# A one-core decoder block with 32 experts: the expert loop's work in another order

## The edit

- **Bias first.** The bias opens the sums. `esel` has 64 rows now, and `bgu` has the gate biases in rows 0 to 31 and the up biases in rows 32 to 63, so each of the four matmuls contracts over 32 rows instead of 128. Two DMAs of 131 KB fill `bgu` where one of 262 KB did, and its clearing is dropped. `esel` is made one expert ahead, from a small table `one_hot`.
- **Gate sums end first.** In the fourth chunk all gate matmuls come ahead of the up matmuls, and a new semaphore `gate_t` lets DVE clip gate while PE still sums up.
- **Halves.** Clip of up, product, transposes and the copy to `actT` go in two halves of 256 columns. DVE multiplies gate and sigmoid first, so that one instruction per half is left behind the up sums.
- **Gather split, transposes in the sums' banks.** 24 gather matmuls come ahead of each half's transposes. The halves go to banks 0 and 1, whose sums DVE has read by then, so the wait for ACT's copy of bank 3 goes.
- **Weighted sum deferred.** The weighted sum of an expert stands behind the first chunk of the next expert, and that of the last expert behind the loop. `gT` and `yS` are zeroed ahead of the loop for the first round.
- **Releases.** The slot of the fourth chunk is released by `gu_t`, and that of the last down chunk by `yd_t`, the end of the down product; before, the last was released by a matmul of the weighted sum.

```diff
@@ SP
-                        sp.wait_ge(used, e * RING + (p * NE * RING + i + 1))
+                        if i in (3, 5):
+                            sp.wait_ge((gu_t, yd_t)[i // 5], e + (p * NE + 1))
+                        else:
+                            sp.wait_ge(used, e * 4 + (p * NE * 4 + min(i, 3) + 1))
...
@@ PE, the loop over experts
+                    pe.wait_ge(esel_v, e + (p * (NE + 1) + 1))
+                    for up in range(2):
+                        for half in range(2):
+                            mm(bk[up][half * SLOTS:(half + 1) * SLOTS, :], esel[NE * up:NE * (up + 1), :],
+                               bgu[NE * up:NE * (up + 1), half * 512:(half + 1) * 512],
+                               start=True, stop=False, skip_group_check=True)
                     pe.wait_ge(xg_a, e + (p * (NE + 1) + 1))
...
+                        if i < 3:
+                            for k in (2 * i, 2 * i + 1):
+                                for up in range(2):
+                                    last = gate_up(k, w, up)
+                            last.then_inc(used, 1)
+                        else:
+                            for k in (6, 7):
+                                last = gate_up(k, w, 0)
+                            last.then_inc(gate_t, 1)
+                            for k in (6, 7):
+                                last = gate_up(k, w, 1)
+                            last.then_inc(gu_t, 1)
+                        if i == 0:
+                            pe.wait_ge(ys_a, e + (p * NE + 1))
+                            combine()
...
-                    gather(e + (p * (NE + 1) + 2))
-                    pe.wait_ge(act_v, e + (p * NE + 1))
-                    pe.wait_ge(xg_a, e + (p * (NE + 1) + 2))
-                    for j in range(4):
-                        last = tr(bk[3][:, j * P:(j + 1) * P], actS[:, j * P:(j + 1) * P], ident[:, :])
-                    last.then_inc(at_t, 1)
-                    pe.wait_ge(at_v, e + (p * NE + 1))
+                    pe.wait_ge(pick_v, e + (p * (NE + 1) + 2))
+                    for part in range(2):
+                        last = gather(range(4 * part, 4 * part + 4))
+                        if part == 1:
+                            last.then_inc(gath_t, 1)
+                        pe.wait_ge(act_v, e * 2 + (p * NE * 2 + part + 1))
+                        for j in (2 * part, 2 * part + 1):
+                            last = tr(bk[part][:, j % 2 * P:(j % 2 + 1) * P], actS[:, j * P:(j + 1) * P], ident[:, :])
+                        last.then_inc(at_t, 1)
...
@@ DVE, the loop over experts
+                    dve.wait_ge(gate_t, e + (p * NE + 1))
+                    v.tensor_scalar(gateS, bk[0][:, :], LIMIT, None, ALU.min).then_inc(clip_v, 1)
+                    select_bias(e + 1)
+                    dve.wait_ge(sig_a, e + (p * NE + 1))
+                    v.tensor_tensor(sigS, gateS, sigS, ALU.mult).then_inc(clip_v, 1)
                     dve.wait_ge(gu_t, e + (p * NE + 2))
...
+                    for half in act_halves:
+                        v.tensor_scalar(upS[:, half], bk[1][:, half], LIMIT, -LIMIT, ALU.min, ALU.max).then_inc(clip_v, 1)
+                    for i, half in enumerate(act_halves):
+                        dve.wait_ge(clip_v, e * 4 + (p * NE * 4 + i + 3))
+                        v.scalar_tensor_tensor(actS[:, half], upS[:, half], 1.0, sigS[:, half],
+                                               ALU.add, ALU.mult).then_inc(act_v, 1)
+                    for i, half in enumerate(act_halves):
+                        dve.wait_ge(at_t, e * 2 + (p * NE * 2 + i + 1))
+                        v.tensor_copy(actT.rearrange("p j h s -> p (j h s)")[:, half], bk[i][:, 0:2 * P]).then_inc(at_v, 1)
```

More of the change, by code:

```diff
@@ L195, in hybrid_moe_kernel @@
         gateS, sigS, upS, actS = (reg_a[:, i * 512:(i + 1) * 512] for i in range(4))
+        act_halves = [slice(i * 2 * P, (i + 1) * 2 * P) for i in range(2)]
         xg = reg_s[:, 0:512].rearrange("p (k s) -> p k s", k=KC)
@@ L835, in open_outputs, with gather @@
                                   start=True, stop=False, skip_group_check=True)
-                        if t == 0:
-                            last.then_inc((gu_t, pg_t)[half], 1)
-            def gather(count):
-                pe.wait_ge(pick_v, count)
-                for k in range(KC):
+                last.then_inc(pg_t, 1)
+            def gather(ks):
+                for k in ks:
                     for t in range(2):
@@ L846, in gather, with combine, gate_up @@
                                       start=(t == 0 and i == 0), stop=(t == 1 and i == 2))
-                last.then_inc(gath_t, 1)
+                return last
+            def combine(marks=((), ())):
+                for t in range(2):
+                    for half in range(2):
+                        r = half * SLOTS
+                        last = mm(bk[4 + 2 * t + half][:, :], gT[r:r + SLOTS, t * P:(t + 1) * P], yS[r:r + SLOTS, :],
+                                  start=False, stop=False, skip_group_check=True)
+                    for mark in marks[t]:
+                        last.then_inc(mark, 1)
+            def gate_up(k, w, up):
+                for half in range(2):
+                    last = mm(bk[up][half * SLOTS:(half + 1) * SLOTS, :], xg[:, k, :],
+                              w[:, k % 2, up * D + half * 512:up * D + (half + 1) * 512],
+                              start=False, stop=(k == KC - 1), skip_group_check=True)
+                return last
             def sweep(p):
@@ L853, in sweep @@
                     pe.wait_ge(part_g, 1)
-                gather(p * (NE + 1) + 1)
+                pe.wait_ge(pick_v, p * (NE + 1) + 1)
+                gather(range(KC)).then_inc(gath_t, 1)
                 if isinstance(p, int):
@@ L895, in sweep @@
                         for j in range(4):
+                            if i == 4 and j % 2 == 0:
+                                pe.wait_ge(at_v, e * 2 + (p * NE * 2 + j // 2 + 1))
                             for half in range(2):
@@ L900, in sweep @@
                         last.then_inc(used if i == 4 else yd_t, 1)
[L901 to L911 removed]
+                pe.wait_ge(ys_a, p * NE + NE + 1)
             sweeps(pe, sweep, MOST)
[L915 removed]
+            combine(((comb0_t,), (done_t,)))
         @block.scalar
@@ L1469, in build_pick, with select_bias @@
                 last.then_inc(pick_v, 1)
+            def select_bias(expert):
+                v.tensor_copy(esel, one_hot[:, bass.ds(expert, 1)].broadcast_to([2 * NE, SLOTS])).then_inc(esel_v, 1)
             def sweep(p):
@@ L1478, in sweep @@
                 build_pick(0)
+                select_bias(0)
                 if isinstance(p, int):
```

75 lines of the change are left out of this document (20 added, 55 removed).

## What the kernel has to compute

```python
logits = (t @ w_router + b_router)
top_logits, top_idx = lax.top_k(logits, TOP_K)          # 4 of 32
gates = jax.nn.softmax(top_logits, axis=-1)
...
hgu = xb @ w_gate_up[e] + b_gate_up[e]                  # 1024 -> 2 x 1024
gate, up = jnp.split(hgu, 2, axis=-1)
gate = jnp.minimum(gate, 7.0)
up = jnp.clip(up, -7.0, 7.0)
act = gate * jax.nn.sigmoid(1.702 * gate)
y = ((up + 1.0) * act) @ w_down[e] + b_down[e]          # 1024 -> 1024
...
out = jnp.einsum('nk,nkd->nd', gates, y)                # weighted sum over a token's experts
```

## The kernel as it stood

| | |
|---|---|
| time, median of 3 runs | 1300.27 us (1300.25 to 1300.4) |
| span of the profiled execution | 1303.3 us, 3.0 us above the median |
| mean granted clock of PE | 0.963 |
| PE busy | 1182.7 us, 91% of the span |
| bytes read | 438.2 MB, of them 402.7 MB expert weights |
| first expert's first matmul to the last expert's last down matmul | 312.68 to 1291.24 us |

### One profiled run, no edit

One profiled execution on the slowest core, in us unless ns is written; L12 is line 12 of the kernel. 1 busy time (PEld: TensorE's weight loads), 2 busy tenths in 40 slices (PEclk: granted clock), 3 DMA queues, 4 the chain that ended last, 5 costly groups with the idle time before them and its releaser, 6 DMA issues.

```text
span 1303.3 us, 17949 instructions
## 1 busy us (share of the span) xinstructions
PE 1182.7 (91%) x7247; PEld 572.8 (44%) x7247; DVE 339.7 (26%) x722; ACT 224.8 (17%) x435; POOL 109.3 (8%) x106
## 2 busy tenths in 40 slices
PE   6989999999988999899999999998989998999996
PEld 5878868875333333333333333333333333333332
DVE  5876662754121111111111111111111111111112
ACT  4664444552010000000000000000000000000001
POOL 2233233650000000000000000000000000000000
PEclk9989999998999999999999999999999999999998
DMA  9233331556999999999999999999999999999990
GB/s 298 79 117 130 130 114 67 203 189 261 393 418 418 418 402 418 405 409 404 409 415 417 398 401 419 415 417 406 398 418 413 417 399 405 414 410 405 398 413 35
DMA packets 87120, 439.64 MB, mean 337 GB/s; under 512 B 6946, under 2 KB 7028, under 8 KB 54292
## 3 DMA queue, kind: packets, MB, share of 16 engines
q1 hardware_dynamic: 86816, 438.70, 84.6%
q0 software_dynamic: 144, 0.52, 0.1%
q10 hardware_dynamic: 132, 0.04, 0.0%
HBM read 438.20 MB, written 1.05 MB: 337 GB/s over the span
## 4 chain that ended last, share of the span: by engine, by line
PE 81%; DVE 11%; issue 4%; ACT 3%; POOL 1%; DMA 0%; ACTq 0%; DVEq 0%; POOLq 0%
PE bank L867 34%; PE bank L897 20%; PE bank L563 8%; PE bank L905 5%; PE bank L874 4%; PE bank L565 4%; DVE reg_a L1496 2%; DVE reg_s L1501 2%; DVE reg_a L1499 2%; DVE reg_a L1494 2%; PE bank L887 2%; ACT reg_s L923 2%; PE bank L631 1%; PE bank L694 1%; DVE reg_c L1210 1%
## 5 line engine op out<-in xcount | busy, mean ns | idle before, releaser
L867 PE MATMUL bank<-ring,reg_s 128*64 128x512 f32 x2048 | 446.5, 594 | 0.0
L897 PE MATMUL bank<-last_slots,reg_s 128*64 128x512 f32 x1024 | 256.7, 659 | 27.5 <-DVE reg_s L1501 27.5
L867 PEld LDWEIGHTS bank<-ring,reg_s 128*64 128x64 f32 x2048 | 144.1, 137 | 298.4 <-issue 298.4
L1493 DVE TENSOR_SCALAR reg_a<-bank 128x512 f32<-128x512 f32 x32 | 22.1, 692 | 805.4 <-PE bank L874 805.4
L897 PEld LDWEIGHTS bank<-last_slots,reg_s 128*64 128x64 f32 x1024 | 80.0, 150 | 183.6 <-issue 183.6
L1104 ACT ACTIVATE reg_a<-reg_a 128x512 f32<-128x512 f32 x32 | 20.2, 631 | 588.5 <-DVE reg_a L1493 588.5
L923 ACT ACTIVATE reg_s<-bank 128x512 f32<-128x512 f32 (+8 forms) x113 | 55.3, 489 | 349.4 <-PE bank L897 320.6
L563 PE MATMUL bank<-uh,wh 128*128 128x272 f32 (+1 forms) x352 | 108.2, 307 | 7.9 <-DVE wl L1171 7.9
L565 PE MATMUL bank<-uh,wl 128*128 128x272 f32 (+1 forms) x352 | 103.4, 294 | 0.0
L563 PE MATMUL bank<-ul,wh 128*128 128x272 f32 (+1 forms) x352 | 103.3, 294 | 0.0
L500 POOL TENSOR_TENSOR wl<-ring,wh 128x512 fp32r<-128x512 f32 x60 | 83.4, 1392 | 124.0 <-ACT wh L923 123.9
(11 more groups left out here) (250 smaller groups left out, 758.2 us busy)
## 6 DMA issues: line engine op xcount, KB each, us to landing
ring<-in_w_gate_up_dram SPq DMA_DIRECT2D x128, 2048.0 KB, 12.6
last_slots<-in_w_down_dram SPq DMA_DIRECT2D x64, 2048.0 KB, 10.0
ring<-in_w_in_dram SPq DMA_DIRECT2D x11, 2048.0 KB, 8.0
ring<-in_w_out_dram SPq DMA_DIRECT2D x4, 2048.0 KB, 7.8
reg_x<-in_x_dram SPq DMA_DIRECT2D x2, 512.0 KB, 3.9
reg_x<-in_x_dram SPq DMA_DIRECT2D x1, 1024.0 KB, 11.9
out_dram<-reg_c SPq DMA_DIRECT2D x2, 512.0 KB, 2.6
reg_c<-in_ffn_norm_w_dram SPq DMA_DIRECT2D x1, 512.0 KB, 9.9
```

The costliest lines, as they stand in the source:

```text
L867: last = mm(bk[up][half * SLOTS:(half + 1) * SLOTS, :], xg[:, k, :], w[:, kk, up * D + half * 512:up * D + (half + 1) * 512], start=(k == ...
L897: last = mm(bk[2][half * SLOTS:(half + 1) * SLOTS, :], actT[:, j, i - 4, :], w[:, j, half * 512:(half + 1) * 512], start=(i == 4 and j == ...
```

## Expected

PE, with clock falls, bounds at 30.67 us per expert; then the 418 GB/s stream at 30.1. Start 317.8 plus 933.2 of stream, landing and last matmuls gives 1257.6; plus 12.06 tail, 1269.7 span; less 3.0, 1267 us (1256 to 1290).

## Timing with the edit

New time over old: 0.9758, so faster.

The changed kernel takes **1269.89 us** (median of 4 runs, 1266.38 to 1273.69), beside 1300.34 for the kernel before (4 runs, 1300.25 to 1300.91). The ratio is **0.9758**, 95% interval 0.9737 to 0.978: 30.45 us less. 1267 was predicted, in 1256 to 1290. The profiled run is the fastest of the four, 1266.38 us with a span of 1264.5; the spans of the others are 1266.5 to 1271.9.

What follows compares the result with a forecast made beforehand.

Steps and rivals of the forecast that it cites:

- The tail: From the last down product's end to the span's end (weighted sum, additions, norm, store): stays at 12.06 us.
- the start that I carried over: Expert 1's first chunk issue: 316.51 before, put at 317.8 because the bias now comes ahead of it.
- The step from span to time: Span of 1303.3 lay 3.0 us above the median 1300.27; that difference was carried over, turning 1269.7 into 1267 us.
- The sum of PE's period: PE's expert at full clock: 29.72 - 0.69 (deferral) - 1.1 (activation) - 0.65 (bias) + 0.38 (shapes) = 27.7 us.
- the activation in halves: Between sums and down product: gate first and half-width steps start the down product earlier, saving 1.1 us per expert.
- the 0.38 charged for changes of tile shape: Two more matmul shape changes per expert on PE, 32-row bias and weighted sum between chunks, at 0.19 us each.
- 27.7 us, or 29.4 with a fall of the clock in every expert: PE's period per expert after the change; a fall from 2.4 to 1.2 GHz around the down product costs 1.69 us.
- Running dry: Rival: PE's clock falls and waits still leave gaps between chunk issues, stream stays at 409 GB/s: 1287 us, chance 0.17.
- Half clock more often: Rival: PE, now pausing for chunks too, falls to half clock more often, at two falls per expert 1316 us; chance 0.07.
- The stream faster than 418: Rival: stream isn't the bound; 1230 us at 435 GB/s, or 1208 us if it follows PE at 27.7; chance 0.10.
- the rival that PE gets no shorter: Rival: PE's expert stays near 30.6 us with bad bounds and falls, so no change, 1300 us; chance 0.04.

Runs made afterwards that it cites:

- the deferral alone: Kernel before with only the weighted sum deferred behind the next expert's first chunk: 1283.65 us, ratio 0.9835 to before.
- the bias alone: Kernel before with only the bias part of the change (32-row products opening the sums), its three PE waits kept: 1301.62 us, ratio 1.0006 to before.
- the two kernels in which it was tried: One unread 128x416 matmul per expert behind the activation's transposes: in the kernel before 1273.74 us; in the kernel before with the bias part 1270.36 us.
- four added matmuls: Changed kernel with four unread 128x416 matmuls per expert behind the third chunk's sums: 1288.8 us, ratio 0.9898 to before.

## Looking back

### Why the prediction was right, and where its steps were off

**The bound moved as forecast.** The stream at 418 GB/s sets 30.11 us per expert, and PE's waits name the chunks' DMAs at L865. From the first issue to the end of the last down product I had 1257.6 - 317.8 = 939.8 us; it is 1252.35 - 310.69 = 941.7. The tail is 12.15 us, where 12.06 was forecast. As a span I had forecast 1269.7; the four spans have a median of 1267.8. In the profiled run the stages ahead of the loop are the larger part of the difference: the start that I carried over, 317.8, lies at the late end of what the profiles show (317.48 without the deferral, 310.69 here). The step from span to time was off as well: each run's time is 1.8 to 2.1 us above its own span, and the 3.0 us that I took off came from an execution of the kernel before that was itself a long one (its span is 1303.3, and the 44 later runs of that kernel have a median span of 1299.1). That 1267 comes within 3 us of 1269.89 is therefore in part luck: the span was forecast 1.9 us too long, and the step from it to the time went 3.0 us down where it should have gone some 2 up.

**The sum of PE's period was mis-sized.** 27.7 us was forecast, 26.84 measured. By terms: the bias gave 29.73 - 29.03 = 0.70 (0.65 saved less half of the 0.38 for shapes was forecast, 0.46), the deferral 0.77 alone and 0.61 on top of the rest (0.50), the activation in halves with what goes with it 29.03 - 27.45 = 1.58 (1.1). Of the 0.38 charged for changes of tile shape little is there: the bias itself takes 1.02 us in place of 1.81, so 0.09 of its saving is lost, and the deferral alone gave 0.77 where the wait that it removes is 0.69. The activation is seen in DVE's timeline of the changed kernel:

```profile
730.54 0.75 DVE L1526 TENSOR_SCALAR reg_a<-bank 128x256 f32<-128x256 f32 x2
731.20 0.75 DVE L1529 SCALAR_TENSOR_TENSOR reg_a<-reg_a 128x256 f32<-128x256 f32 x2
```

The clips begin 0.4 us after the up sums' end at 730.14, and the products 0.66 after the clips, so PE waits 0.40 for the first half, not 0.7, and its down product starts after 733.00 - 730.14 = 2.86 us, not 3.4. So the stream holds PE up for 30.11 - 26.84 = 3.27 us per expert where I had 2.4. That the waits which the rows name come to 2.40 us in the expert above is chance: a row of 16 matmuls ends at 3.65 us when PE then waits, while a chunk takes 3.45 in an unbroken run (13.79/4), and the down product is 7.44 in place of 7.09, so part of the hold-up stands inside the rows. None of this moved the time: once PE is below about 29.7, its length hardly counts.

**What was missed is the worth of the falls.** I costed three edits that shorten PE and let the stream take over from there. The falls went into the sum as something that may stay, "27.7 us, or 29.4 with a fall of the clock in every expert", both under the stream's 30.1; no step asked whether the change would end them, or what that alone is worth. The runs show two things. A saving on PE doesn't stand in full beside the falls: the bias alone saved 0.70 us of PE's expert and the falls took it back, by coming in every expert. And with the falls gone and PE no shorter, the loop of the kernel before is 986.8 - 957.5 = 29.3 us shorter, of the 33.0 that the change brings. So ending the falls is enough for most of the gain, and in the two kernels in which it was tried, one matmul in the wait for the activation's copy ends them. The changed kernel has no falls and a shorter PE, and no run has its PE with falls: with one in every expert it would need 26.84 + 1.69 = 28.53 us, an estimate, still below 29.7, so the shorter PE might have done alone. That the shorter wait (0.40 us, and none behind it) is what ends the falls in the changed kernel is likely by these runs, but was not isolated.

**The rivals.** Running dry, 409 GB/s: no, the slices hold 416 to 419 from the loop's second whole one on. Half clock more often: no; here PE waits up to 1.4 us for a chunk, 80 times, at a granted clock of 1.00. The rule cited for it, from the Trainium skill, "TensorE: Matmul & The Clock Gate", HAM oscillation, is about waits for DMA that are longer than these. The Trainium skill, "TensorE: Matmul & The Clock Gate", A second HAM failure mode: psum-queue depth-cycling, comes nearer to what the kernel before does: it tells of a kernel in which PE idles briefly and often between groups of matmuls, and its clock swings between the two levels. The bias alone agrees, with waits of 1.1, 0.9 and 0.7 us on DVE and ACT and a fall in every expert. The stream faster than 418: not with these rows; the rival that PE gets no shorter, at 30.6 us and 1300, is what the bias alone became.

### What to carry to other kernels

Before costing microseconds taken off an engine, ask whether its clock falls in the stage, and try a throwaway matmul in the wait ahead of the fall: here one line was worth 27 us, and the bias's real saving of 0.7 us per expert was worth nothing while the falls stayed. When the next bound is only 2% away, most of a rework's savings lie beyond it; work out the period below which next to nothing more is gained, with the lead of what is loaded ahead in it (29.7 us here, not 30.1). Then look at the new bound itself: longer runs in the weights' layout gave 1.9% on top of the change and nothing without it.

### What the runs showed of the hardware

- **Falls of the clock can make up for savings.** At full clock the kernels before, with the bias and with the deferral need 29.72, 29.03 and 28.96 us per expert; with their falls 30.67, 30.72 and, in the first stretch of the last, 30.66.
- **Longer packets move faster.** From 440 to 800 us 147.3 MB come in 24797 packets in the kernel before, and 147.8 MB in 10156 in the same kernel with long rows. Runs of 4 and 8 KB have become runs of 16 KB; where the stream isn't held up, that is 429 in place of 418 GB/s. In the changed kernel the median packet of 4 KB takes 164 ns and of 8 KB 314, and with long rows one of 16 KB takes 613: for 16 KB that is 656, 628 and 613 ns. The Trainium skill, "DMA: Bandwidth & Descriptors", Why small descriptors are slow (HBM only), names a fixed overhead for each packet, which fewer and longer packets pay less often. The trace agrees in direction; that this overhead is the cause isn't shown.
- **Work behind the loop starts late.** The weighted sum moved behind the loop waits 1.62 us there, where it waited 0.69 inside, and 4.95 in the kernel with four added matmuls.
